# Projection of the per-layer embedding moved ahead of the experts, and the last stage of a decoder layer reordered

## The diff under test

`project_p` leaves the last stage. Its nine products are now computed between the last output projection and the first expert, copied out by ScalarE (`p_out`) and stored to a spare part of `yrows`, one 128 x 1,024 tile after another; the last stage loads them back (`load_pj`). In the last stage TensorE turns tile n+1 before it multiplies tile n, the end of tile n (product, residual, norm) is done by the engines in the next turn of the loop, between the steps of the tiles ahead, the residual goes to GpSimd (`residual3`), and the expert rows are loaded three tiles ahead, before the store of the older tile is waited for. Beside this, the gate weights get a second load buffer and their loads are issued one step earlier, the index copy of the scatter runs ahead of its waits, and some semaphores are merged.

```diff
-        wproj = at(R1 + 2048, PC, D)
+        pjt = [at(R1 + 2048 + D * j, D) for j in range(2)]
+        wproj = at(R5, PC, D)
...
-        pT = [side[1][:, PC * j:PC * (j + 1), :] for j in range(2)]
+        pT = [side[1][:, PC * i:PC * (i + 1), :] for i in range(4)] + [at(R5 + 4096 + PC * P * i, PC, P) for i in range(2)]
+        wple = [at(R1 + 8192, D), side[1][:].rearrange("p a b -> p (a b)")]
+        pj_stage = [at(R5 + 2048, D), at(R5 + 2048 + D, D), gfin, at(RT + 2048, D)]
...
+        def pj_rows(n):
+
+            return a["yrows"][bass.ds(n * P + 2 * TOK + P, P), :]
...
-            def load_p(n, j):
-                if late(n, 2):
-                    sp.wait_ge(pr_ps, n - 1)
-                sp.dma_start(pT[j], a["pT"][bass.ds(n, 1)].rearrange("a p k t -> (a p) k t")).then_inc(pT_in[j], 16)
-
+            def load_p(n):
+                if n >= 6:
+                    sp.wait_ge(pr_ps, n - 5)
+                sp.dma_start(pT[n % 6], a["pT"][n]).then_inc(pT_in[n // 6], 16)
+
+            sp.wait_ge(catT_c, 2 * NT)
+            sp.dma_start(wproj, a["w_proj"]).then_inc(pw_in, 16)
+            sp.wait_ge(h_rdy, NT - 1)
+            for n in range(6):
+                load_p(n)
...
-            sp.dma_start(gfin, a["g_final"].to_broadcast([P, D])).then_inc(pw_in, 16)
             sp.dma_start(g1[:], a["g_ple"].to_broadcast([P, D])).then_inc(pw_in, 16)
-            load_p(0, 0)
-            load_p(1, 1)
+            for n in range(6, NT):
...
+            def load_pj(n, j):
+                if late(n, 2):
+                    sp.wait_ge(mix_rdy, 2 * n - 3)
+                sp.dma_start(pjt[j], pj_rows(n)).then_inc(pj_in[j], 16)
+
             sp.wait_ge(moe_done, 1)
-            sp.dma_start(wproj, a["w_proj"]).then_inc(pw_in, 16)
+            for i in range(4):
+                sp.wait_ge(pj_st[i], PJ_ST[i])
             sp.wait_ge(y_all, 1)
             load_y(0, 0)
             load_y(1, 1)
-
-
+            sp.dma_start(gfin, a["g_final"].to_broadcast([P, D])).then_inc(pw_in, 16)
+            load_pj(0, 0)
+            load_pj(1, 1)
+            load_y(2, 0)
 
             def y_final(n, j):
                 sp.wait_ge(y_rdy, n + 1)
@@ -663,12 +686,11 @@
 
             with sp.Fori(0, (NT - 3) // 2) as i:
                 for j in range(2):
-                    load_y(2 * i + j + 2, j)
-                    load_p(2 * i + j + 2, j)
+                    load_y(2 * i + j + 3, 1 - j)
                     y_final(2 * i + j, j)
-            load_y(NT - 1, 0)
-            load_p(NT - 1, 0)
+                    load_pj(2 * i + j + 2, j)
             y_final(NT - 3, 0)
+            load_pj(NT - 1, 0)
             y_final(NT - 2, 1)
...
+            def residual3(n, j):
+                pl.wait_ge(mix_rdy, 2 * n + 1)
+                pl.tensor_tensor(mixd[j], mixd[j], h[:, bass.ds(n, 1), :].rearrange("p a b -> p (a b)"), ALU.add).then_inc(mix_rdy, 1)
+
+            tiles(pl, residual3)
...
+            def p_out(n):
+                act.wait_ge(pr_ps, n + 1)
+                if n == 2:
+                    act.wait_ge(h_rdy, NT)
+                if n >= 4:
+                    act.wait_ge(pj_st[n % 4], 16 * (n // 4))
+                act.activation(pj_stage[n % 4].rearrange("p (a b) -> p a b", b=512), psum[:, 3 + 2 * (n % 2):5 + 2 * (n % 2), :],
+                               ACT.Copy).then_inc(pj_sb, 1)
+                act.wait_ge(pj_sb, n + 1)
+                act.dma_start(pj_rows(n), pj_stage[n % 4]).then_inc(pj_st[n % 4], 16)
+
+            p_out(0)
             act.wait_ge(gd_rdy, 1)
             act.activation(gsc, gd, ACT.Exp).then_inc(ge_rdy, 1)
+            p_out(1)
             act.wait_ge(dv_rdy, 1)
             act.activation(one["ev"], one["dv"], ACT.Exp).then_inc(ev_rdy, 1)
+            p_out(2)
             warm(ACT.Silu, 2)
...
                     split_gu(t, t, half)
+                    if t + half:
+                        p_out(2 + 2 * t + half)
+            p_out(6)
             act.wait_ge(pos_rdy, 1)
             count = act.value_load(plan[0:1, EXTRA + 2:EXTRA + 3], min_val=0, max_val=EXTRA)
+            p_out(7)
             xgT_out(0, 0)
+            p_out(8)
...
                 if not (isinstance(n, int) and n == NT - 1):
                     x3T_out(n + 1, 1 - j)
+                if late(n, 1):
+                    out_square(n - 1, 1 - j)
                 if not (isinstance(n, int) and n >= NT - 2):
                     h_square3(n + 2, j)
                 gate_sig(n, j)
-                out_square(n, j)
...
             embeds(act, embed)
+            out_square(NT - 1, 0)
...
+            def gated(n, j):
+                dve.wait_ge(sg_rdy, n + 1)
+                dve.wait_ge(pj_in[j], 8 * (n - j) + 16)
+                dve.tensor_tensor(mixd[j], mixd[j], pjt[j], ALU.mult).then_inc(mix_rdy, 1)
 
             def finish(n, j):
-                dve.wait_ge(sg_rdy, n + 1)
-                dve.wait_ge(pr_ps, n + 1)
-                dve.tensor_tensor(mixd[j], mixd[j], psum[:, 4:6, :].rearrange("p a b -> p (a b)"), ALU.mult).then_inc(mix_rdy, 1)
-                dve.wait_ge(mix_rdy, 2 * n + 1)
-                dve.tensor_tensor(mixd[j], mixd[j], flat(n), ALU.add).then_inc(mix_rdy, 1)
                 dve.wait_ge(std4_rdy, n + 1)
                 dve.reciprocal(rst[:, j:j + 1], std[:, j:j + 1]).then_inc(rst4_rdy, 1)
                 dve.wait_ge(rst4_rdy, n + 1)
                 dve.scalar_tensor_tensor(yo[j], mixd[j], rst[:, j:j + 1], gfin, ALU.mult, ALU.mult).then_inc(y_rdy, 1)
 
             def embed(n, j):
+                if late(n, 1):
+                    gated(n - 1, 1 - j)
                 if not (isinstance(n, int) and n == NT - 1):
                     x3T_out(n + 1, 1 - j)
-                if not (isinstance(n, int) and n >= NT - 2):
+                more = not (isinstance(n, int) and n >= NT - 2)
+                if more:
                     combine(n + 2, j)
-                finish(n, j)
+                if late(n, 1):
+                    finish(n - 1, 1 - j)
+                if more:
+                    norm_x3(n + 2, j)
 
             dve.wait_ge(moe_done, 1)
 
-            dve.wait_ge(pw_in, 32)
+            dve.wait_ge(pw_in, 48)
             combine(0, 0)
+            norm_x3(0, 0)
+            combine(1, 1)
             x3T_out(0, 0)
-            combine(1, 1)
+            norm_x3(1, 1)
             embeds(dve, embed)
+            gated(NT - 1, 0)
+            finish(NT - 1, 0)
...
+            def project_p(n):
+                if n == 0:
+                    pe.wait_ge(pw_in, 16)
+                pe.wait_ge(pT_in[n // 6], 48 if n >= 6 else 96)
+                if n == 1:
+                    pe.wait_ge(xn2T_a, NT)
+                    pe.wait_ge(xn2T_v, NT)
+                if n >= 2:
+                    pe.wait_ge(pj_sb, n - 1)
+                for half in range(2):
+                    for k in range(PC):
+                        x = pe.matmul(psum[:, 3 + 2 * (n % 2) + half, :], pT[n % 6][:, k, :], wproj[:, k, half * 512:(half + 1) * 512],
+                                      start=k == 0, stop=k == PC - 1)
+                x.then_inc(pr_ps, 1)
...
             tiles(pe, mix)
+            project_p(0)
             turn_xn2(NT - 1, 0)
             route(NT - 1, 0)
-
+            project_p(1)
+            project_p(2)
...
             pe.matmul(psum[:, 1, 0:NT * NE], ones16[:], Msum, start=True, stop=True).then_inc(rk_ps, 1)
+            for n in range(3, 6):
+                project_p(n)
...
             x.then_inc(ids_ps, 1)
+            project_p(6)
+            project_p(7)
...
             turn_xg(0, 0)
+            project_p(8)
             experts(pe, expert, lambda k: None)
...
-            def project_p(n, j):
-                if not late(n, 1):
-                    pe.wait_ge(pw_in, 48)
-                pe.wait_ge(pT_in[j], 8 * (n - j) + 16)
-                if late(n, 1):
-                    pe.wait_ge(mix_rdy, 2 * n - 1)
-                for half in range(2):
-                    for k in range(PC):
-                        x = pe.matmul(psum[:, 4 + half, :], pT[j][:, k, :], wproj[:, k, half * 512:(half + 1) * 512],
-                                      start=k == 0, stop=k == PC - 1)
-                x.then_inc(pr_ps, 1)
...
             def embed(n, j):
-                gate_half(n, j, 0)
-                if late(n, 1):
-                    project_p(n, j)
+                first = not late(n, 1)
+                if first:
+                    gate_half(n, j, 0)
                 if not (isinstance(n, int) and n == NT - 1):
                     turn_x3(n + 1, 1 - j)
+                if not first:
+                    gate_half(n, j, 0)
                 gate_half(n, j, 1)
 
-            project_p(0, 0)
```

More of the change, by code:

```diff
@@ L89, in constants, with experts @@
     return c
-def experts(eng, body, between):
+def experts(eng, body, between, ahead=None):
     for t in range(NE):
@@ L100, in experts @@
         elif not 4 <= t < NE - 4:
+            if ahead:
```

(98 more changed lines are left out.)

## The program it belongs to

```python
h = h + hier_moe(rmsnorm(h, g_ffn), ...)          # two experts of 32 for each token
xn = rmsnorm(h, g_ple)
h = h + jax.nn.sigmoid(xn @ w_ple_gate) * (p_l @ w_ple_proj)
y = rmsnorm(h, g_final)
```

## The kernel as it stood

| | before |
|---|---|
| time, median of 3 (lowest to highest) | 1159.94 us (1158.19 to 1160.58) |
| profiled execution: time, span | 1157.36 us, 1155.5 us |
| busy over the span: TensorE, VectorE, ScalarE, GpSimd | 88%, 62%, 40%, 29% |
| last stage, 1005 to 1135 us: busy TensorE, VectorE, ScalarE, GpSimd | 110.94, 62.23, 51.66, 0.00 us of 130 |
| routing gap, 550 to 580 us: busy TensorE, VectorE | 3.96, 25.20 us of 30 |
| granted TensorE clock, 550 to 580 us, and 610 to 700 us | 0.50 and 1.00 of full speed |

### Profiler output for the unedited kernel

How to read it: one execution, slowest core, us unless ns; L and a number is a source line. 1 busy time by engine, 2 the same in 40 slices (tenths; PEclk the granted TensorE clock), 3 DMA queues, 4 the chain that set the end, 5 groups by cost and what they waited for, 6 DMA issues and landing times.

```text
span 1155.5 us, 14882 instructions
## 1 busy us (share of the span) xinstructions
PE 1017.3 (88%) x4992; PEld 550.3 (48%) x4992; DVE 719.6 (62%) x758; ACT 467.6 (40%) x647; POOL 337.6 (29%) x327
## 2 busy tenths in 40 slices
PE   4899979999999798998159999999999886887986
PEld 3555535555555464555125555555555442433432
DVE  6169856676676685443867777777777562544453
ACT  7333112332222523331326655555555451334343
POOL 0578234566521431110032433333333211000000
PEclk9999988999999889999569999999999999899988
DMA  8443230000001503224468999999999964131311
GB/s 259 117 151 90 12 9 1 1 0 0 0 0 59 183 1 110 73 73 152 185 227 337 422 398 353 371 356 395 372 377 352 353 214 165 40 118 60 118 60 55
DMA packets 51916, 191.16 MB, mean 165 GB/s; under 512 B 19279, under 2 KB 20576, under 8 KB 36898
## 3 DMA queue, kind: packets, MB, share of 16 engines
q1 hardware_dynamic: 41218, 172.76, 42.0%
q0 software_dynamic: 10656, 17.86, 4.2%
HBM read 180.45 MB, written 31.09 MB: 183 GB/s over the span
## 4 chain that ended last, share of the span: by engine, by line
PE 61%; DVE 18%; ACT 7%; DMA 7%; issue 4%; POOL 1%; DVEq 1%; SPq 0%; ACTq 0%; POOLq 0%
PE psum L1892 16%; PE psum L1663 12%; PE psum L1910 9%; PE psum L1806 8%; DVE arena L1222 6%; PE psum L1879 3%; DMA arena<-yrows 3%; PE psum L1971 2%; DVE arena L1512 2%; DVE arena L1590 2%; DMA arena<-in_w_ple 1%; PE psum L1848 1%; PE psum L1730 1%; PE psum L1729 1%; ACT arena L1066 1%
## 5 line engine op out<-in xcount | busy, mean ns | idle before, releaser
L1892 PE MATMUL psum<-arena 128*128 128x512 f16 x888 | 201.7, 384 | 16.6 <-DVE arena L1512 9.2
L1222 DVE SCALAR_TENSOR_TENSOR arena<-arena,wc x120 | 184.9, 1541 | 17.3 <-DVE arena L1222 17.0
L1512 DVE SCALAR_TENSOR_TENSOR arena<-arena 128x2048 f16<-128x2048 f32 x74 | 169.1, 2294 | 19.8 <-ACT arena L1066 19.8
L1663 PE MATMUL psum<-arena 128*128 128x512 f16 (+1 forms) x864 | 156.1, 335 | 0.6 <-ACT arena L903 0.6
L1892 PEld LDWEIGHTS psum<-arena 128*128 128x128 f16 x888 | 87.3, 99 | 117.7 <-DVE arena L1512 10.3
L1066 ACT ACTIVATE arena<-arena 128x2048 f16<-128x2048 f32 x74 | 139.8, 1902 | 0.0
L1910 PE MATMUL psum<-arena 128*128 128x512 f32 x296 | 133.2, 593 | 1.2 <-DVE arena L1526 1.2
L1663 PEld LDWEIGHTS psum<-arena 128*128 (+1 forms) x864 | 68.9, 99 | 80.4 <-issue 12.7
L1655 PE MATMUL psum<-arena 128*128 128x384 f16 x576 | 95.8, 330 | 5.7 <-ACT arena L903 3.3
L1806 PE MATMUL psum<-arena 128*128 128x512 f16 x432 | 96.8, 381 | 0.8 <-DVE arena L1350 0.8
L1910 PEld LDWEIGHTS psum<-arena 128*128 128x128 f32 x296 | 53.4, 190 | 54.6 <-issue 54.5
(11 more groups left out here) (243 smaller groups left out, 1343.7 us busy)
## 6 DMA issues: line engine op xcount, KB each, us to landing
arena<-in_w_gu SPq DMA_DIRECT2D x74, 1024.0 KB, 9.2
arena<-in_w_dn SPq DMA_DIRECT2D x37, 1024.0 KB, 7.7
arena<-yrows SPq DMA_DIRECT2D x18, 512.0 KB, 4.7
side<-in_w_tok SPq DMA_DIRECT2D x16, 388.0 KB, 3.3
arena<-in_x SPq DMA_DIRECT2D x9, 512.0 KB, 4.3
side<-in_x SPq DMA_DIRECT2D x9, 512.0 KB, 4.0
xn<-arena SPq DMA_DIRECT2D x9, 512.0 KB, 2.9
out_y<-arena SPq DMA_DIRECT2D x9, 512.0 KB, 3.0
```

The source lines that it names most:

```text
L1222: dve.scalar_tensor_tensor(acc, src, w[:, k:k + 1], acc, ALU.mult, ALU.add).then_inc(conv, 1)
L1512: dve.scalar_tensor_tensor(wgu[sl][1][:, 4 * u:4 * u + 4, :], raw[sl][:, 4 * u:4 * u + 4, :], WS, wgu[sl][0][:, 4 * u:4 * u + 4, :], ALU.m ...
L1663: x = pe.matmul(out, xnT[w][:, k, bass.ds(n * P, P)], wtok[m][:, k, col:col + width], start=k + w + m == 0, stop=k == KC - 1 and w == 1)
L1892: x = pe.matmul(psum[:, 2 + sl, :], xgT[sl][w][:, k, :], wgu[sl][m][:, k, :], start=k + w + m == 0, stop=k == KC - 1 and w == 1)
```

## Expected

The prediction took a serial loop of store, load and end of tile to bound the last stage, with TensorE setting the turn once it is broken. Its sum was 1159.9 - 47 + 4.5 - 3 = about 1114 us, range 1102 to 1128.

## Timing with the edit

Change in run time: -4.4%.

The changed kernel takes 1108.62 us (median of 4, 1106.91 to 1111.24) against 1160.25 us for the kernel before (median of 4): a ratio of 0.956 (95% interval 0.954 to 0.958), 51.6 us less. The profiled execution took 1106.91 us, with a span of 1105.1 us. The forecast was 1114 us, range 1102 to 1128.

What follows compares the result with a forecast made beforehand.

Steps and rivals of the forecast that it cites:

- A serial loop: Last stage: store, expert-row load, combination and end of tile run behind each other, 19.25 us a turn; no engine is the bound.
- 12 us allowed: Last stage after the change: TensorE sets the turn at 11.2 us; 12 allowed for VectorE's late norm and the shared load queue.
- Six and a half turns: Last stage: about 6.5 turns lie in the serial loop, each giving back 7.2 us, 47 us in all.
- 47 - 3 = 44: Last stage: 47 us given back by the loop's turns, less about 3 us lost in the first turn.
- break the loop: Last stage: expert rows load ahead of the store, and a tile's end runs beside the next tile's matmuls; 47 us gained.
- The first turn: Start of the last stage: tile 2's turn waits for its norm with nothing behind it, losing about 3 us.
- the tail: End of the kernel: GpSimd's slower addition loses about 1.5 us.
- The routing gap: Before the experts: nine products, 33 us of TensorE, fit in time VectorE's ranking fills and keep the clock up; 3 us gained.

## Looking back

### Why the prediction was right

The main cause of the 51.6 us is the last stage: from its first combination to the sigmoid of its last tile it took 116.59 us instead of 166.55, because a turn of its loop fell from 19.25 to 11.23 us.

- **A serial loop, not an engine, was to bound the last stage.** Right. With the projection's products left out of eight of the nine tiles of the old kernel, the turn stayed at 19.41 us and the kernel took 1156.17 us. With only the expert rows loaded ahead of the older tile's store it took 1134.15 us, with turns of 14.67 us.
- **Then TensorE was to set the turn, at 10.36 + 0.87 us of gate matmuls and transposes, with 12 us allowed.** The mechanism was right, the allowance too large: 11.23 us. With a product of the projection's size put back in each turn of the new order, each turn grew by its 3.43 us, and the kernel took 1132.45 us. Six and a half turns at 8.0 us saved, less the first turn's wait, make 49.3 us; the stage gave 49.96, where the prediction had 47 - 3 = 44.
- **The change was to take the projection out and break the loop.** Right as a sum, but the prediction had one loop where there were two. With the load order and the removal of the products, and nothing else, the turn was still 14.67 us and the one run took 1126.6 us: VectorE and ScalarE did the end of tile n in series with the split and the combination of tiles n+1 and n+2. The third part, the end of a tile done a turn later beside the next tile's matmuls, its residual on GpSimd, and the transposes ahead of the gate product, is therefore needed too: with it, in the changed kernel, the last stage falls from 132.94 to 116.59 us. Which piece of this third part matters was not run. The three parts don't add up one by one: the removal of the products is worth about 5 us in the old loop, 7.5 with only the load order changed, and about 24 in the new order.
- **The first turn was to lose 3 us, the tail 1.5.** Right: TensorE waited 2.80 us for the norm of tile 2, and the tail grew by 1.20 us, about what GpSimd's addition takes longer than VectorE's (2.34 against 1.23 us).
- **The routing gap was to gain 3 us.** The term was sized too small: 5.85 us by the third expert tile, 1.94 of it ahead of the experts' first gate product and the rest in the first two of these. The transposes and the routing product had been at half clock, as expected (1.98 against 0.89 us, 3.61 against 1.96), and the first two gate products of the experts too (7.58 and 7.04 us against 5.35), which the prediction left out. Products of that size without any use, in the gap of the old kernel, gave 4.16 us by the third expert tile and took it to 1156.56 us, about 5 us less. The Trainium skill, TensorE: Matmul & The Clock Gate, part 1, says that half clock is the default state and that activity releases it; the traces agree, with a granted clock of 0.50 between 550 and 580 us before, and 1.00 and 0.77 in the two halves of it after.
- **Not foreseen, and cancelling in part.** VectorE waits for the final norm's gain before its first combination, though only the end of a tile reads it, and its load now stands behind four loads of expert rows: from the last expert tile's gate product to the first combination it takes 29.80 us instead of 24.59. One semaphore counts three loads, and the gain's is the last. TensorE, idle for 21.8 us there, then runs at half clock: the first half of a gate product takes 7.89 us, where it takes 5.18 later and took 6.96 at this place before. That is read from the traces; a kernel that waits later was not run. And the second buffer for the gate weights keeps the experts' lead: with the old loading put back into the changed kernel the experts, from the third tile to the last, took 2.55 us longer and the kernel took 1112.56 us. That its whole time is worse is not beyond the uncertainty of the ratios.

That the forecast came within 5.5 us of the measured time is in part luck: 6 us too little for the stage, 3 for the gap and 1 for the experts stand against the 5.2 us that it did not see. The terms, from the two traces: +0.24 up to the last output projection, -5.85 in the gap, -1.24 in the experts, +5.21 ahead of the last stage, -49.96 in it, +1.20 in the tail; together the 50.4 us between the spans.

### What to carry to other kernels

Read a loop turn by turn from the chain of waits, and after a fix that would break it look for the next loop of nearly the same length: here the load behind the store (19.25 us), then the program order of VectorE and ScalarE and TensorE's work (both 14.67 us), then TensorE's work alone (11.23 us). Work that is taken off an engine pays only once that engine sets the turn: the same products were worth 5 us or 24, by which loop stood around them. Work that has to be done anyway is well placed where its engine would idle, and may pay twice by keeping the engine's clock up.

### What the runs showed of the hardware that was not expected

GpSimd's addition delays VectorE when the two overlap. In the timeline of the changed kernel (start us, us, engine) the split from PSUM (L1656) beside the addition takes its usual 1.23 us, but the two combinations (L1645), with two operands in SBUF, take 3.60 us instead of the 2.67 of a later turn, the last line, where they start after the addition has ended:

```profile
1005.55 2.34 POOL L869 TENSOR_TENSOR arena<-arena 128x1024 f32<-128x1024 f32 x1 [42.28 <-DVE arena L1662]
1005.63 1.23 DVE L1656 TENSOR_TENSOR arena<-psum,arena 128x1024 f16<-128x1024 f32 x1 [0.16 <-ACT arena L1193]
...
1006.77 3.60 DVE L1645 SCALAR_TENSOR_TENSOR arena<-arena,w 128x1024 f32<-128x1024 f32 x2
...
1065.42 2.67 DVE L1645 SCALAR_TENSOR_TENSOR arena<-arena,w 128x1024 f32<-128x1024 f32 x2 [1.89 <-DMA arena<-yrows]
```

In the changed kernel with a product of the projection's size put back on TensorE in each turn, the addition and the combinations overlap more, and these take 4.00 us:

```profile
1049.01 2.35 POOL L869 TENSOR_TENSOR arena<-arena 128x1024 f32<-128x1024 f32 x1 [12.32 <-DVE arena L1662]
...
1049.88 4.00 DVE L1645 SCALAR_TENSOR_TENSOR arena<-arena,w 128x1024 f32 x2
```

The nine additions of the changed kernel all take 2.34 to 2.35 us, so the instruction that starts later pays: the first combination ends 1.1 us after the addition in both traces, where it takes 1.28 us when alone. The Trainium skill, SBUF — State Buffer, "Who interferes with whom", says that a VectorE instruction with two SBUF inputs contends with a GpSimd instruction that reads SBUF, that one with at most one SBUF input, outside the 2-port modes, does not, and that the order of issue decides who blocks; all three agree with these rows. Here it costs nothing on the chain, which is TensorE's. In a loop bound by VectorE, moving a step to GpSimd should give back part of what it saves; no run here has such a loop.
